# Grouped attention: value products directly behind the score products, mask products and second transposes behind them

### Which function is being tuned?

```python
def sink_attend(q, segments, sink):
    scores = []
    for k, v, mask in segments:
        s = jnp.einsum('bqhgd,bkhd->bhgqk', q, k) * WIN_SCALE
        scores.append(s if mask is None else jnp.where(mask, s, NEG_INF))
    ...
    p = jax.nn.softmax(jnp.concatenate(scores + [sink_col], axis=-1), axis=-1)
    ...
        outs.append(jnp.einsum('bhgqk,bkhd->bqhgd', p[..., start:start + n], v))
        ...
    return sum(outs[1:], outs[0])
```

### What does the change do?

In mode "b" the value products of unit s - 1 move from the end of the step to right behind the score products of unit s + 3; the two mask products follow them, then the second head's transposes. The semaphore that tells VectorE that scores are ready is raised by the score products where there is no mask, else by the mask products. Modes "a" and "c" keep their order.

```diff
+            def masked(u):
+
+                return u < len(units) and ph.mode == "b" and first_key(ph, u) == 0
...
-                        masked = ph.mode == "b" and kc == 0
-                        last = pe.matmul(o, q[half, b, cols], k[half, kb, ks], start=True, stop=not masked)
-                if ph.mode == "b" and kc == 0:
-                    other = (1 - qt) * P
-                    for n in range(2):
-                        last = pe.matmul(ps[:, SCORE + 2 * e + n, other:other + P], ident_r[:, :], mask_r[:, qt, :],
-                                         start=False, stop=True)
+                        last = pe.matmul(o, q[half, b, cols], k[half, kb, ks], start=True, stop=not masked(u))
+                if not masked(u):
+                    last.then_inc(done["score"], 1)
+
+            def masks(u):
+                qt = units[u][1]
+                other = (1 - qt) * P
+                for n in range(2):
+                    last = pe.matmul(ps[:, SCORE + 2 * (u % 2) + n, other:other + P], ident_r[:, :], mask_r[:, qt, :],
+                                     start=False, stop=True)
                 last.then_inc(done["score"], 1)
...
             scores(1)
+            for u in (0, 1):
+                if masked(u):
+                    masks(u)
             yield
             scores(2)
+            if masked(2):
+                masks(2)
             for s in range(ph.steps):
                 if s < len(units):
                     turn(s, 0)
                 yield
                 if s + 3 < len(units):
                     scores(s + 3)
+                if ph.mode == "b":
+                    if 1 <= s <= len(units):
+                        weighted(s - 1)
+                    if masked(s + 3):
+                        masks(s + 3)
                 if many == 2 and s < len(units):
                     turn(s, 1)
                 if ph.mode == "a":
                     for b in ended(ph, s - 5):
                         turn_output(b)
-                if 1 <= s <= len(units):
+                if ph.mode != "b" and 1 <= s <= len(units):
                     weighted(s - 1)
                 yield
```

### Where does the old version spend its time?

One profiled execution on the slowest core, in us unless ns is written; L12 is line 12 of the kernel. 1 busy time (PEld: TensorE's weight loads), 2 busy tenths in 40 slices (PEclk: granted clock), 3 DMA queues, 4 the chain that ended last, 5 costly groups with the idle time before them and its releaser, 6 DMA issues.

```text
span 2769.1 us, 42026 instructions
## 1 busy us (share of the span) xinstructions
PE 2694.7 (97%) x15406; PEld 2257.3 (82%) x15406; DVE 1745.0 (63%) x2891; ACT 1240.7 (45%) x2212; POOL 220.3 (8%) x302
## 2 busy tenths in 40 slices
PE   8999999999999999999999999999999999998998
PEld 6888898886766776788888898888988777877996
DVE  6777366657755443358676385773667886646764
ACT  3222355227655444445222353222553576554543
POOL 0011010110100000010000000010102110000000
PEclk8999999999999999999999999999999999999999
DMA  7555357431111221145455455553555322424654
GB/s 277 181 188 194 102 163 242 130 106 39 47 46 39 73 91 39 54 160 184 160 195 163 119 174 183 189 193 109 157 189 175 122 77 70 127 83 152 230 179 152
DMA packets 105634, 384.42 MB, mean 139 GB/s; under 512 B 12049, under 2 KB 12321, under 8 KB 103569
## 3 DMA queue, kind: packets, MB, share of 16 engines
q1 hardware_dynamic: 85250, 303.34, 33.9%
q0 software_dynamic: 20240, 79.14, 8.8%
HBM read 379.27 MB, written 3.16 MB: 138 GB/s over the span
## 4 chain that ended last, share of the span: by engine, by line
PE 87%; DVE 8%; ACT 3%; DMA 1%; issue 1%; POOL 0%; SPq 0%; DVEq 0%; ACTq 0%; POOLq 0%
PE ps L2186 23%; PE ps L2194 22%; PE ps L2187 22%; PE ps L956 4%; PE ps L935 3%; PE ps L918 2%; DVE wlo L1613 2%; PE ps L2250 1%; PE ps L908 1%; PE ps L2252 1%; PE ps L2247 1%; PE ps L2126 1%; PE ps L2277 1%; PE ps L2274 1%; PE ps L2278 1%
## 5 line engine op out<-in xcount | busy, mean ns | idle before, releaser
L1613 DVE TENSOR_TENSOR wlo<-raw,whi 128x1024 fp32r<-128x1024 f32 x570 | 695.9, 1229 | 414.4 <-ACT whi L1233 413.3
L1233 ACT ACTIVATE whi<-raw 128x1024 fp32r<-128x1024 f32 x570 | 603.1, 1058 | 503.4 <-PE ps L2194 411.8
L2186 PE MATMUL ps<-xhi,whi 128*128 128x512 f32 (+1 forms) x2432 | 819.6, 351 | 6.5 <-DVE xlo L1804 5.3
L2187 PE MATMUL ps<-xlo,whi 128*128 128x512 f32 (+1 forms) x2432 | 812.1, 348 | 0.0
L2186 PEld LDWEIGHTS ps<-xhi,whi 128*128 128x128 f32 x2432 | 461.3, 190 | 71.0 <-DVE xlo L1804 6.5
L2187 PEld LDWEIGHTS ps<-xlo,whi 128*128 128x128 f32 x2432 | 461.6, 190 | 57.1
L2194 PE MATMUL ps<-xhi,wlo 128*128 128x512 f32 (+1 forms) x2432 | 505.1, 350 | 2.7 <-DVE wlo L1613 2.7
L2194 PEld LDWEIGHTS ps<-xhi,wlo 128*128 128x128 f32 x2432 | 399.2, 190 | 60.6 <-DVE wlo L1613 3.3
L1943 DVE SCALAR_TENSOR_TENSOR work<-ada,work 128x1024 f32<-128x1024 f32 x256 | 299.6, 1221 | 5.9 <-DMA ada<-in_ada_rows 5.9
L806 DVE TENSOR_REDUCE mx<-ps 128x2 f32<-128x1024 f32 (+1 forms) x120 | 125.2, 1045 | 185.6 <-PE ps L914 81.5
L2186 PE MATMUL ps<-ghi,whi 128*128 128x256 f32 (+1 forms) x792 | 233.5, 320 | 0.1
(11 more groups left out here) (253 smaller groups left out, 3438.7 us busy)
## 6 DMA issues: line engine op xcount, KB each, us to landing
raw<-in_ffn_in SPq DMA_DIRECT2D x192, 512.0 KB, 4.8
ada<-in_ada_rows POOLq DMA_DIRECT2D x128, 512.0 KB, 4.0
raw<-in_merge SPq DMA_DIRECT2D x96, 512.0 KB, 3.5
raw<-in_ffn_out SPq DMA_DIRECT2D x72, 512.0 KB, 3.6
raw<-in_v_a SPq DMA_DIRECT2D x32, 512.0 KB, 4.3
raw<-in_qk_a SPq DMA_DIRECT2D x32, 512.0 KB, 3.5
raw<-in_ffn_out SPq DMA_DIRECT2D x36, 384.0 KB, 3.2
raw<-in_out_rows SPq DMA_DIRECT2D x22, 512.0 KB, 3.5
```

The costliest lines, as they stand in the source:

```text
L1233: act.activation(whi[:, g.ring(SPLIT), :], raw[:, g.ring(RAW), :], ACT.Copy).then_inc(hi_ready, 1)
L1613: dve.tensor_tensor(wlo[:, g.ring(SPLIT), :], raw[:, g.ring(RAW), :], whi[:, g.ring(SPLIT), :].bitcast(F32), ALU.subtract).then_inc(lo_rea ...
L2186: pe.matmul(o, w, hi[:, first + c, ph.span], start=start, stop=False)
L2187: pe.matmul(o, w, lo[:, first + c, ph.span], start=False, stop=False)
```

### How fast was the old version?

| | |
|---|---|
| median of 3 runs | 2768.34 us |
| span of the profiled execution | 2769.1 us |
| TensorE busy (PE) | 2694.7 us, 97% |
| VectorE, ScalarE busy | 1745.0 us, 1240.7 us |
| chain that ended last: PE, DVE, ACT | 87%, 8%, 3% |
| 800 to 850 us (grouped attention, first layer): PE, DVE, ACT busy | 49.66, 29.07, 28.68 us |
| 2300 to 2320 us (grouped attention, second layer): PE, DVE, ACT busy | 20.00, 14.34, 13.11 us |
| granted TensorE clock in both stretches | 1.00 |

### Faster or slower?

New time over old: 1.0035, so close to no change.

The changed kernel takes 2779.74 us (median of 6 runs, 2777.22 to 2780.77) against 2768.52 us (6 runs, 2767.23 to 2771.83) for the kernel before. The ratio is 1.0035, 95% interval 1.0025 to 1.0045: slower by about 10 us (the two medians are 11.2 us apart).

A forecast was written before the change was run, and what follows sets the result against it. The prediction took TensorE to bound the kernel. Stalls of 19 us, less 3, 6 and 4 us, gave +6 us: 2774.5 us, range 2763 to 2784.

The forecast's parts named there:

- bare ends, 10 + 9 in the first layer and 4 in the second: Step ends without projections after the second transposes: 14 stalls of 0.9 us plus 9 of 0.7 us cost 19 us.
- waits for the copies that were there before: At transposes: 3 us off for earlier waits and hidden switching gaps; 4 us off as second transposes gain distance.
- one change of array shape less per step: Value products directly behind half-array score products need one shape change less: 0.12 us in each of 48 steps, 6 us saved.
- Number of bare ends: Places between second and next first transposes without a projection: 19 in the first layer, 4 in the second.
- Size of a stall: TensorE waiting for the bank copy at a step end without projections: about 0.9 us, or 0.7 us for 256-key units.
- The way to the other side: Score and value products follow without drain, saving 15 us; half the stalls real: near 2758 us. Faster by over 0.2%: chance 0.14.
- Late mask products: Later mask products delay the maxima by 1 us, but scores are used almost three steps later: nothing added.

### Why was the prediction right, and where its sizes were off?

**The main cause.** The value products used to stand between a step's second transposes and the next step's first ones. Both write one PSUM bank, which ScalarE must copy out in between. The change took the value products away from there. Where no projection follows (a bare end), TensorE now waits for the copy: 1.40 to 1.44 us from start to start for a unit with 512 keys (1.49 once), against 0.38 us where a projection follows, and mostly 0.97 to 1.00 us (1.12 and 1.16 in two places) against 0.17 us with 256 keys. The two stretches of grouped attention grew by 9.1 us in sum, of the 10.0 us by which the profiled execution grew. With the changed order kept and the same projections given only at the ends of steps, which left 7 of 23 such ends bare, the kernel took 2765.53 us instead of 2779.74, less than the 2769.6 us of the kernel before. With that placing alone in the old order it took 2773.59 us. So it is the cover of the ends that makes the difference.

**The forecast** was 6 us slower, 2774.5 us; the run showed about 10 us, inside the range given. The direction came from the right mechanism; the errors of its terms partly cancel, which is luck: the stalls were 3.3 us too small, the savings 2.2 us too small, and 2.2 us of other waits were not in it. Its terms, against starts read from the two traces (the sums are worked out over all places):

| term | forecast | measured |
|---|---|---|
| bare ends, 10 + 9 in the first layer and 4 in the second | +19 | +22.3: 19.9 from start to start less 14 x 0.38, and 9.2 less 9 x 0.17 |
| waits for the copies that were there before | -3 and -4 | -7.9 |
| one change of array shape less per step | 48 x 0.12 = -6 | 43 x 0.17 = -7.3 |
| value products that wait in the last steps | none | +1.4 |
| a transpose in the second layer that waits longer behind a projection | none | +0.8 |
| sum | +6 | +9.3; the two stretches grew by 9.1 |

**Number of bare ends: right.** Where projections stand is fixed arithmetic, and the changed kernel shows just the 19 and 4 ends that were forecast, at which transposes follow transposes.

**Size of a stall: too small.** Forecast were stalls of 0.9 us (512 keys) and 0.7 us (256 keys), measured 1.04 and 0.85 us on average. The copy begins 0.69 us after the start of four transposes (843.44 to 844.13 in the timeline of after), lasts 0.60, and the next transposes start 0.15 us after its end. Those hand-over times lie on both sides of the copy; the forecast took about 1.3 us from start to start where 1.40 to 1.44 us were measured. This is the largest part of the miss, 3 us.

**Old waits: nearly right in sum, by luck; wrong in place.** The forecast took 7 us off for them and for shape changes hidden under stalls, 4 us of it between a step's two transposes, where the second would gain distance from the first copy. Only 1.1 us were there. Some 3.0 us lay behind the narrow value products of 256-key units (0.59 us, not enough for a copy), and 3.7 us at three ends or pairs that were bare already. That a stall hides part of a shape change no run shows apart.

**The saved change of shape: right, and larger.** 0.55 us from transposes to value products became 0.38 to 0.41 us from transposes to a projection. It was saved at 43 places and not in all 48 steps: transposes were followed by value products 46 times before and 3 times after. With the mask products moved between score and value products, 0.09 us came back at each of 26 places, 2.3 of the 3.1 us by which the two stretches grew over those of the changed kernel.

**The way to the other side: refuted.** The strongest rival (2758 us) supposed that score products in 64-row halves and value products in 64-column halves follow each other without TensorE having to run empty in between. Four score products take 1.06 us to whatever follows: full-array mask products before, value products after. Where two sets of score products stand directly together, eight take 1.92 us, so the second set adds only 0.86; the 0.20 us of leaving the shape is paid to value products as to any other. The Trainium skill says, in TensorEngine Tiling (Array Packing), Key Properties, that changing the tiling mode drains TensorE; the trace agrees, with 0.20 us out of the row halves and 0.17 us from transposes into the column halves (0.09 us from mask products or projections).

**Late mask products: rightly priced at nothing.** VectorE's waits for mask products rose from 49.0 to 67.3 us, yet with the mask products put back behind the score products the changed kernel took 2782.09 us, no less than 2779.74. With them alone moved, by 0.2 to 0.4 us instead of 1.0, the old order took 2768.47 against 2769.6 us. So that wait is off the path; the forecast's reason fits, that the scores are made almost three steps before their transposes.

**Not in the forecast:** near the end there are no more score products, so moved value products come right behind the first transposes. One waits 0.8 us for the copy of the output bank, and the last 0.5 us for the copy of the second transposes.

**What stays open:** about 1 us of the difference lies outside the two stretches of grouped attention. Between them the changed kernel took 2.1 us more than the kernel before (1334.1 against 1332.0 us), with more time at the lower of the two granted clock levels. The kernel with the masks put back has the same stalls and took 1331.6 us there, so nothing here says that the stalls cause it. Nor can 1 us be told from scatter: the first stretch begins between 767.5 and 771.6 us in the six profiled kernels, whose code up to there is the same.

### What carries over to other kernels?

Before a block of work is moved for a cheaper neighbour, ask what it covered where it stood: a buffer with one copy needs other work behind each use, enough for the copy and the hand-over on both sides of it, at every place, not on average (here 1.4 us from start to start for a 0.60 us copy, of which the transposes themselves fill 0.38). An average cover by a fixed share hides the bare places; count them. With the shared work put where the cover was missing, the same order turned from a loss (ratio 1.0035) into a small gain (0.9986, interval 0.9977 to 0.9995).

### What did the runs show of the hardware?

Row halves and column halves of the array are different shapes to TensorE: 1.06 us for four 512-wide score products, whether value products or full-array products follow, but 0.86 us when more score products of the same shape do. A round of one PSUM bank (four transposes written, one copy of 0.60 us by ScalarE, the next transposes) took 1.40 to 1.44 us from start to start with nothing between. A busy share of 97% hid all of it: the page's TensorE line hardly moved (2694.7 to 2693.9 us) while the span grew by 10.0 us.
